# Order of work around the down projections of a fused decoder layer: weight combination, constants, LayerNorm columns, last tiles through PSUM, rotating output banks

**Trace summary.** One profiled execution on the slowest core, in us unless ns is written; L12 is line 12 of the kernel. 1 busy time (PEld: TensorE's weight loads), 2 busy tenths in 40 slices (PEclk: granted clock), 3 DMA queues, 4 the chain that ended last, 5 costly groups with the idle time before them and its releaser, 6 DMA issues. The chain is left out here.

```text
span 2628.8 us, 31978 instructions
## 1 busy us (share of the span) xinstructions
PE 2490.7 (95%) x12781; PEld 2112.4 (80%) x12781; DVE 1664.5 (63%) x2265; ACT 902.4 (34%) x1280; POOL 250.5 (10%) x308
## 2 busy tenths in 40 slices
PE   7999999999989999999999999989699999999995
PEld 6888888887768888888978777877588888888774
DVE  5666666567865655765566765565766666565687
ACT  4222222333433237333364322262322222224342
POOL 3000000000140000030000311200400000000012
PEclk9999999999999999999999999999899999999998
DMA  3232222375433332333332434524122222227542
GB/s 134 89 107 89 92 89 92 137 236 167 130 117 97 113 114 69 103 110 97 105 95 91 126 117 138 166 66 151 37 77 95 87 104 92 100 89 237 179 133 104
DMA packets 226418, 300.21 MB, mean 114 GB/s; under 512 B 13888, under 2 KB 166960, under 8 KB 223440
## 3 DMA queue, kind: packets, MB, share of 16 engines
q1 hardware_dynamic: 212080, 241.48, 29.0%
q0 software_dynamic: 12592, 55.55, 5.6%
q10 hardware_dynamic: 1600, 1.16, 0.1%
HBM read 243.94 MB, written 55.18 MB: 114 GB/s over the span
## 5 line engine op out<-in xcount | busy, mean ns | idle before, releaser
L1736 PE MATMUL ps<-xc_hi,u_hi 128*128 128x512 f32 x1232 | 483.7, 393 | 0.0
L1737 PE MATMUL ps<-xc_lo,u_hi 128*128 128x512 f32 x1232 | 481.0, 390 | 0.0
L1738 PE MATMUL ps<-xc_hi,u_lo 128*128 128x512 f32 x1232 | 480.5, 390 | 0.0
L441 DVE TENSOR_TENSOR w_lo<-raw,w_hi 128x1024 fp32r<-128x1024 f32 x198 | 262.7, 1349 | 195.4 <-ACT w_hi L435 194.7
L1738 PEld LDWEIGHTS ps<-xc_hi,u_lo 128*128 128x128 f32 x1232 | 231.7, 188 | 49.1
L1736 PEld LDWEIGHTS ps<-xc_hi,u_hi 128*128 128x128 f32 x1232 | 232.1, 188 | 45.8 <-issue 0.2
L1737 PEld LDWEIGHTS ps<-xc_lo,u_hi 128*128 128x128 f32 x1232 | 232.2, 188 | 45.0
L435 ACT ACTIVATE w_hi<-raw 128x1024 fp32r<-128x1024 f32 x198 | 204.1, 1054 | 185.3 <-PE ps L1738 149.8
L1736 PE MATMUL ps<-w_hi,xg_hi 128*128 128x512 f32 (+1 forms) x720 | 247.4, 344 | 9.1 <-DVE w_lo L441 7.5
L1736 PE MATMUL ps<-b_hi,h_hi 128*128 128x512 f32 x616 | 244.4, 397 | 11.7 <-DVE b_lo L1221 9.4
L1737 PE MATMUL ps<-w_lo,xg_hi 128*128 128x512 f32 (+1 forms) x720 | 243.3, 338 | 0.0
(11 more groups left out here) (273 smaller groups left out, 4541.2 us busy)
## 6 DMA issues: line engine op xcount, KB each, us to landing
raw<-in_w_in SPq DMA_DIRECT2D x90, 512.0 KB, 3.8
wa<-in_ffn_wi SPq DMA_DIRECT2D x88, 512.0 KB, 3.6
h_raw<-h_spill SPq DMA_DIRECT2D x154, 256.0 KB, 2.8
h_spill<-tm POOLq DMA_DIRECT2D x22, 1024.0 KB, 4.1
b_raw<-in_ffn_wo SPq DMA_DIRECT2D x66, 256.0 KB, 3.7
raw<-in_w_in SPq DMA_DIRECT2D x96, 128.0 KB, 2.4
raw<-in_w_in SPq DMA_DIRECT2D x48, 256.0 KB, 3.1
raw<-in_w_br_ret SPq DMA_DIRECT2D x24, 512.0 KB, 4.3
```

Of the source, the lines that this page charges most:

```text
L441: nc.vector.tensor_tensor(wslot(n, True), raw[:, s * D:(s + 1) * D], fr(wslot(n, False)), ALU.subtract).then_inc(lo_ready, 1)
L1736: mm(out, a_hi, b_hi, start=first, stop=False)
L1737: mm(out, a_hi, b_lo, start=False, stop=False)
L1738: return mm(out, a_lo, b_hi, start=False, stop=last)
```

**Timings so far.**

- median time: 2637.97 us
- profiled execution, its own time: 2630.86 us
- its span in the trace: 2628.8 us
- TensorE busy: 2490.7 us, 95%
- VectorE busy: 1664.5 us, 63%
- ScalarE busy: 902.4 us, 34%
- GpSimd busy: 250.5 us, 10%
- mean granted TensorE clock: 0.982
- DMA, mean: 114 GB/s

**Computes.**

```python
def layer_norm(x, g, b):
    mu = jnp.mean(x, axis=-1, keepdims=True)
    xc = x - mu
    var = jnp.mean(xc * xc, axis=-1, keepdims=True)
    return xc * lax.rsqrt(var + LN_EPS) * g + b

def swiglu(x, wi, wo):
    g, u = jnp.split(x @ wi, 2, axis=-1)
    return (jax.nn.silu(g) * u) @ wo

def trunk_layer(x, ...):
    x = layer_norm(ALPHA * x + 0.5 * swiglu(x, ffn_wi[0], ffn_wo[0]), ln_g[0], ln_b[0])
    q_a, k_a, v_a, q_r, k_r, v_r, g_r, gate_a, gate_b = split(x @ w_in)
    o_a = windowed_attention(rope(q_a), rope(k_a), v_a)
    o_r = group_norm(retention(rope(q_r), rope(k_r), v_r)) * jax.nn.silu(g_r)
    merged = jax.nn.sigmoid(gate_a) * (o_a @ w_br_attn) + jax.nn.sigmoid(gate_b) * (o_r @ w_br_ret)
    x = layer_norm(ALPHA * x + merged @ w_o, ln_g[1], ln_b[1])
    x = layer_norm(ALPHA * x + 0.5 * swiglu(x, ffn_wi[1], ffn_wo[1]), ln_g[2], ln_b[2])
```

**Modification.** The third product's combined weight t2 is made ahead of the low parts of the step before it. The mixer's constants are loaded by GpSimd's queue in place of ScalarE's. The first three weight pieces of the mixer are loaded at three later or earlier steps without their own wait. Tile 8's affine goes from GpSimd to VectorE, in both FFNs. VectorE's affines of tiles 0 to 3 are split into a multiply in one step and an add in the next. GpSimd makes the LayerNorm columns of all of tiles 4 to 7 ahead of any affine. In the second FFN the second-half statistics of tiles 4 to 7 are made during the seventh product, and after it these tiles are normalised into PSUM banks, multiplied by VectorE from there (into PSUM for tiles 6 and 7), and the bias is added by GpSimd (4, 5) and VectorE (6, 7). WO rotates its four banks on through all of its 24 products of a group.

```diff
 # SyncE, ffn(f)
-                    if f == 0 and t == 6 * KD + 5:
-                        sp.wait_ge(d_lo_ready, 6 * KD)
-                        for n in range(RAW):
-                            load_piece(n)
+                    if f == 0 and t in (6 * KD + 4, 6 * KD + 6, 6 * KD + 8):
+                        load_piece((t - 6 * KD - 4) // 2)
 # GpSimd, ffn(f); load_consts is ScalarE's function of before, with pool.dma_start
                 if f == 0:
                     pool.wait_ge(tile_out, 24)
                     load_cs(0)
-                    pool.wait_ge(d_lo_ready, 6 * KD + 8)
-                    load_ln_rows(1, ln_gm, ln_bm, ln_rows_mix)
-                affine(k, NT - 1)
+                    load_consts()
                 for t in range(4, 8):
                     rstd(k * NT + t + 1, t)
-                    if t > 4 and t - 1 not in DVE_AFFINE[k]:
-                        affine(k, t - 1)
-                if 7 not in DVE_AFFINE[k]:
-                    affine(k, 7)
+                for t in range(4, 8):
+                    if f == 0:
+                        affine(k, t)
+                    elif t not in DVE_AFFINE[k]:
+                        pool.wait_ge(scaled_last, t - 3)
+                        nc.gpsimd.tensor_tensor(y_tile(t), y_tile(t), ln_bd[:], ALU.add).then_inc(ln_affine, 1)
+                if f == 0:
+                    load_ln_rows(1, ln_gm, ln_bm, ln_rows_mix)
 # ScalarE
-                    if f == 0 and t == 6 * KD + 3:
-                        act.wait_ge(tile_out, 24)
-                        load_consts()
             pace = Pace(act, split_hi, 0)
             ffn(0)
-            pace.upto(MSLOTS)
-            act.wait_ge(const_loaded, 16 * (len(consts) + 2))
+            pace.upto(MSLOTS + 1)
             for t in range(4, 8):
                 hat(0, t)
+            act.wait_ge(const_loaded, 16 * 10)
 ...
             ffn(1)
             for t in range(4, 8):
-                hat(2, t)
+                act.wait_ge(ln_rstd, hat_count(2, t))
+                if t == 7:
+                    act.wait_ge(scaled_last, 1)
+                else:
+                    act.wait_ge(tile_out, 28 + (24, 26, 28)[t - 4])
+                nc.scalar.activation(two_banks(LAST_BANK[t]), y_tile(t), ACT.Identity, bias=nmr[:, t:t + 1],
+                                     scale=rs[:, t:t + 1]).then_inc(ln_hat, 1)
 # VectorE, step_lo: the two low parts now stand after the t2 block
-                tt(h_lo[s][:], h_raw[s][:], fr(h_hi[s][:]), ALU.subtract)
-                tt(b_lo[s][:], step_source(q, k, s), fr(b_hi[s][:]), ALU.subtract).then_inc(d_lo_ready, 1)
                 if 2 * KD - 1 <= t < 3 * KD - 1:
 ...
                     tt(part(t2, k2), b_raw[s2][:], part(t1, k2), ALU.subtract).then_inc(t2_ready, 1)
-                elif q == 3:
+                tt(h_lo[s][:], h_raw[s][:], fr(h_hi[s][:]), ALU.subtract)
+                tt(b_lo[s][:], step_source(q, k, s), fr(b_hi[s][:]), ALU.subtract).then_inc(d_lo_ready, 1)
+                if q == 3:
 # VectorE, step_extras; affine_scale is affine's multiply, affine_shift its add
-                if q == 5 and 8 <= r <= 9:
-                    affine(2 * f, r - 8)
-                if q == 6 and 0 <= r <= 1:
-                    affine(2 * f, r + 2)
+                if q == 5 and r in (7, 9):
+                    affine_scale(2 * f, (r - 7) // 2)
+                if q == 5 and r in (8, 10):
+                    affine_shift(2 * f, (r - 8) // 2)
+                if q == 6 and r in (6, 8):
+                    affine_scale(2 * f, 2 + (r - 6) // 2)
+                if q == 6 and r in (7, 9):
+                    affine_shift(2 * f, 2 + (r - 7) // 2)
+                if q == 6 and 6 <= r <= 9 and f:
+                    half_stats(r - 2, 1)
+                if q == 6 and r == 10 and f:
+                    affine_scale(2 * f, NT - 1)
+                    affine_shift(2 * f, NT - 1)
 # VectorE, after ffn(0)'s tile_stats of tiles 4 to 7
+            affine_scale(0, NT - 1)
+            affine_shift(0, NT - 1)
 # VectorE, after ffn(1)
-            product_evac(1, 6)
+            for i in range(4):
+                t = 4 + i
+                product_done(1, 6, i)
+                y_out(1, 6, t, 0, 1.0, bank(down_bank(6, i)))
+                dve.wait_ge(tile_out, 28 + 25 + i)
+                link(nc.vector.bn_stats(st6[:, 12 * t:12 * t + 6], y_half(t, 0)))
+                nc.vector.bn_aggr(mv[:, 2 * t:2 * t + 2], st6[:, 12 * t:12 * t + 12]).then_inc(ln_aggr, 1)
             for t in range(4, 8):
-                tile_stats(1, t)
-            for t in (5, 6, 7):
-                affine(2, t)
+                dve.wait_ge(ln_hat, hat_count(2, t))
+                dst = two_banks(LAST_BANK[t]) if t in DVE_AFFINE[2] else y_tile(t)
+                tt(dst, two_banks(LAST_BANK[t]), ln_gd[:], ALU.mult).then_inc(scaled_last, 1)
+            for t in (6, 7):
+                dve.wait_ge(scaled_last, t - 3)
+                tt(y_tile(t), two_banks(LAST_BANK[t]), ln_bd[:], ALU.add).then_inc(ln_affine_v, 1)
 # TensorE, WO (VectorE's evacuation reads the same banks)
-                        if q >= 4 or x:
-                            pe.wait_ge(wacc_done, k - 3 if q >= 4 else 24 * G + 6 * x)
+                        if 6 * x + q >= 4:
+                            pe.wait_ge(wacc_done, k - 3)
-                            ins = three(bank([2, 5, 6, 7][q % 4], R), ...
+                            ins = three(bank([2, 5, 6, 7][(6 * x + q) % 4], R), ...
 # module
-DVE_AFFINE = {0: (0, 1, 2, 3), 1: (6, 7, 8), 2: (0, 1, 2, 3, 5, 6, 7)}
+DVE_AFFINE = {0: (0, 1, 2, 3, 8), 1: (6, 7, 8), 2: (0, 1, 2, 3, 8, 6, 7)}
+LAST_BANK = {4: 0, 5: 3, 6: 5, 7: 0}
```

More of the change, by code:

```diff
@@ L387, in hybrid_layer @@
         ln_aggr, ln_rstd, ln_hat, ln_affine = [sem(n) for n in ("ln_aggr", "ln_rstd", "ln_hat", "ln_affine")]
+        scaled_last = sem("scaled_last")
         dve_step, pool_step, act_step = sem("dve_step"), sem("pool_step"), sem("act_step")
@@ L675, in affine, with load_consts @@
                 nc.gpsimd.tensor_tensor(y_tile(t), y_tile(t), b_rows[0:R, :], ALU.add).then_inc(ln_affine, 1)
+            consts = [(ret_mask, c["ret_mask"]), (kdec_t, c["kdec_t"]), (qdec_t, c["qdec_t"]),
+                      (att_mask, c["att_mask"]), (att_mask_s, c["att_mask_s"]), (batch_cols, c["batch_cols"]),
+                      (sinks, c["sinks"]), (sinks_s, c["sinks_s"])]
+            def load_consts():
+                for dst, src in consts:
+                    pool.dma_start(dst[:, 0:src.shape[1]], src).then_inc(const_loaded, 16)
+                for dst, src in ((ret_mask_s, c["ret_mask_s"]), (batch_rows, c["batch_rows"])):
+                    pool.dma_start(dst[0:SR, :], src).then_inc(const_loaded, 16)
             def load_cs(G):
@@ L799, in _ @@
         def _(act):
-            consts = [(ret_mask, c["ret_mask"]), (kdec_t, c["kdec_t"]), (qdec_t, c["qdec_t"]),
-                      (att_mask, c["att_mask"]), (att_mask_s, c["att_mask_s"]), (batch_cols, c["batch_cols"]),
-                      (sinks, c["sinks"]), (sinks_s, c["sinks_s"])]
             act.dma_start(ident[:], c["ident"]).then_inc(ident_loaded, 16)
             act.dma_start(fold[:], c["fold"]).then_inc(ident_loaded, 16)
[L806 to L810, removed]
             def xT_evac(v, t, dst, width, col):
@@ L1162, in affine, with affine_scale, affine_shift @@
                 tt(y_tile(t), y_tile(t), b_rows[0:R, :], ALU.add).then_inc(ln_affine_v, 1)
+            scaled = {}
+            def affine_scale(k, t):
+                R = rows_of(t)
+                dve.wait_ge(ln_rows_down, 16 * k + 32)
+                dve.wait_ge(ln_hat, hat_count(k, t))
+                scaled[k, t] = mark(tt(y_tile(t), y_tile(t), ln_gd[0:R, :], ALU.mult))
+            def affine_shift(k, t):
+                dve.wait_ge(dve_step, scaled[k, t])
+                tt(y_tile(t), y_tile(t), ln_bd[0:rows_of(t), :], ALU.add).then_inc(ln_affine_v, 1)
             def combos(f, p):
@@ L1368, in product_evac, with half_stats @@
                     tt(out[:], es_a[:], bank(7), ALU.add).then_inc(es_ready, 1)
+            def half_stats(t, half):
+                dve.wait_ge(dve_step, last_y[t, half])
+                return mark(nc.vector.bn_stats(st6[:, 12 * t + 6 * half:12 * t + 6 * half + 6], y_half(t, half)))
             def tile_stats(f, t):
@@ L1712, in _ @@
                         ysl = y[0:R, t * D + (q % 2) * 512:t * D + (q % 2) * 512 + 512]
-                        stt(ysl, ysl, ALPHA if x == 0 else 1.0, bank([2, 5, 6, 7][q % 4], R), ALU.mult, ALU.add)\
+                        stt(ysl, ysl, ALPHA if x == 0 else 1.0, bank([2, 5, 6, 7][(6 * x + q) % 4], R), ALU.mult, ALU.add)\
                             .then_inc(wacc_done, 1)
@@ L2227, in _ @@
                         k = 24 * G + 6 * x + q
-                        if q >= 4 or x:
-                            pe.wait_ge(wacc_done, k - 3 if q >= 4 else 24 * G + 6 * x)
+                        if 6 * x + q >= 4:
```

(3 more changed lines are left out.)

**Outcome.** The kernel now needs 0.92% less time.

The changed kernel takes 2612.38 us (median of 4 runs, 2603.94 to 2613.33), against 2637.58 us before (4 runs). The ratio is 0.9908, with a 95% interval of 0.9893 to 0.9924: about 24 us, 0.9%, faster. The likeliest case of the prediction was 2598 us, and its range ended at 2611.

What follows compares the result with a forecast made beforehand. The prediction took TensorE to bound the kernel. Stalls 21, WO's banks 6, t2 6 and the tail 8.5 summed to 41 us, taken as 40, so 2598 us, range 2589 to 2611.

Steps and rivals of the forecast that it cites:

- the handover: First FFN to mixer: with LayerNorm columns ahead of GpSimd's affines, TensorE's 7.5 us stall on w_lo goes, counted in full.
- The tail: After the last evacuation: 21.6 us becomes 13 with GpSimd's affine of tile 4 off the chain, saving 8.5 us.
- PSUM operands spare VectorE the wait: In the ending, VectorE operations that read PSUM should not wait for GpSimd; no size of its own.
- ten constant loads issued by ScalarE: Handover to the mixer: these loads cause TensorE's 3.0 us wait on xg_lo, which the change ends.
- a short wait: A short wait of TensorE on b_lo that ends, counted as 1 us.
- the 5.2 us stall behind GpSimd's affine of tile 8: TensorE's longest wait on b_lo, 5.2 us, ends when VectorE makes that affine.
- slow matmuls: After two long stalls matmuls come 0.43 us apart for some 4 us, costing about 2 us more each, 4 together.
- The prediction's counter-case: Seventh product: VectorE's steps grow to 3.0 to 3.6 us, low parts come late, time 2646 us; chance of slower 0.02.
- the bank order: WO: of TensorE's 10.0 us waiting on y, rotating the banks saves 6; the rest is late evacuations.
- Making t2 first: Third product: ends the 3.19 us loop through t2, where matmuls need 2.72; 3 us in each FFN, 6 together.

**Why the prediction was right in direction and too large.**

The change makes the kernel 24 to 25 us faster where 40 were forecast. The measured gain has two main causes. The first is the end of the kernel: from the last evacuation's start to the end of the span 13.7 us in place of 22.3, and 22.4 again with only the ending put back. The second is the loading of the mixer's first three weight pieces at three steps: the first FFN's last two products took 6.4 us less, and with the pieces loaded together again 8.5 us more. The shortfall has one main cause: the long waits that the prediction took away did go, but two others, of 9.9 and 4.3 us, stood in their place. With the first removed the handover from the first FFN to the mixer was 11.3 us shorter, with the second removed the second FFN's last two products were 4.9 us shorter. Both together were not run; 2612.4 less these two gives an estimate of 2596 us, close to the forecast.

- The tail was right in mechanism and size: 8.5 us forecast, 8.7 in the trace. VectorE's multiplies and adds that read PSUM ran at 1.1 to 1.2 us each, those beside GpSimd too.
- In the handover TensorE had waited 7.5 us for a weight's low part, w_lo, because two normalisations stood behind GpSimd's affines; this wait ended as forecast, with the LayerNorm columns ahead of the affines (the longest on w_lo is now 0.9 us; this part was not undone by itself). The step that failed is that nothing would follow it, so that its whole price was counted as gain. GpSimd's eight affine instructions now lie across the first head's rope. Five of the rope's six VectorE instructions with both inputs in SBUF took 1.54 to 2.42 us in place of 0.29, and TensorE waited 9.9 us for ScalarE's copy v_r, which stands behind the rope. The prediction had this very rule in its tail (PSUM operands spare VectorE the wait) and did not ask what the rope reads. With these affines held until the rope was done, the handover fell from 36.6 to 25.3 us and the kernel took 2598.93 us. The page "SBUF — State Buffer" of the Trainium skill says, under "Who interferes with whom", that a VectorE instruction with two SBUF inputs contends with a GpSimd instruction that reads SBUF, that the port pair which the two share is an exclusive lock, and that issue order decides which of them blocks. The trace agrees: a rope instruction of 0.29 us alone that began 0.11 us after a GpSimd instruction of 2.38 us ended 0.15 us after it.
- In the first FFN TensorE's 3.0 us wait on xg_lo, a low part for the mixer, ended, but not for the reason given, ten constant loads issued by ScalarE. With the constants left on GpSimd and the three weight pieces loaded together the wait was back, at 5.5 us: nine issues in a row, 5.56 us, stood ahead of a load of h_raw, a step's block, in SyncE's queue, and ScalarE waited 8.4 us for that load. The first FFN's last two products gave 6.4 us, more than the 4 forecast (3.0 and 1 for a short wait).
- In the second FFN the 5.2 us stall behind GpSimd's affine of tile 8 ended as forecast. In the trace of before one VectorE affine instruction took 3.25 us there, not 1.22, beside GpSimd's:

```profile
2574.72 3.25 DVE L1162 TENSOR_TENSOR y<-y,ln_b_down 128x1024 f32<-128x1024 f32 x1
```

- Yet the second FFN's last two products gained 2.0 us, not the 7 forecast (the stall and 2 for slow matmuls). The add of tile 3 had moved to a later step, the store of tile 3 waits for it, and the last h_raw load stands behind that store in SyncE's queue: issued 0.4 us after the add, 3.2 us to land, a stall of 4.3 us. With the stores issued behind the load the two products took 65.2 us, not 70.1, and the kernel 2602.28 us. The prediction's counter-case (VectorE's longer steps make low parts late) had the place right and the mechanism wrong: with the queue freed, 0.6 us of waiting was left.
- TensorE's wait on y in the mixer's output projection was over-read: 6 of its 10.0 us were ascribed to the bank order, but 8.0 us of it remained with the banks rotated, and undoing the rotation cost 3.0 us. In the first two token groups eight transposes for the next group stand between two passes over the banks, about 1 us each time, and those groups gained 0.3 and 0.4 us; the third, which has none, gained 2.3 us.
- Making t2 first was worth 2.8 us on average over six traces (3.4 in the changed kernel's own), not 6. It takes the loop through t2 away, but VectorE now waits for the next step's block before it makes this step's low parts, and the chain of waits shows those loads, up to 3.3 us, in place of t2. That this wait is what holds the rest is read from the chain; it was not tried by itself.

By the stretches of the two profiled executions, the sum of the misses is 7 us in the handover (9.5 forecast, with slow matmuls; 2.3 found), 5 in the second FFN, 3 in the output projection and 2 to 3 in the third product, less 2 to 3 gained above forecast in the first FFN: about 15 us, the distance from 40 to 25.

**What to carry to other kernels.**

When GpSimd's work is moved, list what VectorE does in the new stretch and mark each instruction with both inputs in SBUF: in a chain of short ones each can pay up to a whole GpSimd instruction, here 2.42 us for 0.29. When an operation is put at a later step, look up every queue that waits for it, and what stands behind that wait: here a store held a load, and nine prefetches held another. And a total of waits is no price: look at where each wait stands, and whether other work covers it.

**What the runs showed of the hardware.**

The same work in the last token group's attention took 73.0 to 80.3 us in eight traces, 74.8 us before and 80.3 after the change, with a granted TensorE clock from 1690 to 1800 us of 0.94 and 0.88 (0.97 in the trace with 73.0, 0.86 in one with 80.2). In that stretch TensorE waits often for ScalarE and VectorE. Its length alone is as large as most parts of this change, so a part was judged by its own stretch and not by the whole time. After the 4.3 us stall of the second FFN matmuls came 0.43 us apart for some 3 us, at the lower of TensorE's two clock levels (1.2 GHz; the mean granted clock from 2588 to 2592 us was 0.57), and then 0.23 us apart again, at 2.4 GHz.
